# Out-projection, memory values and queries in one block, attention heads turned in place, and a shorter seam after the first squared network

## The edit

The out-projection of the mixer, the memory values and the queries become one list of 24 jobs in one block over four PSUM banks; the normalization of `h` runs beside the values, its transposes come after the fifth value job, and the queries wait for the normalized columns by semaphores. The small product of the attention bias table moves along into that block. In the attention all four scores come first, each head into a bank of its own; the probabilities are divided by their sum before they are turned, and the values are multiplied with the operands exchanged, so that the output comes out in columns and the turning block goes away. The last of the expert weights asked for ahead is asked for at the start of the out-projection after the attention rather than after the fourth score. At the seam `keep_running` goes from 14 to 8 products and the two between the row tiles go; the turned columns stay in banks 4 to 7 and are taken in the block of the first mix, two of them by VectorE and six by ScalarE.

```diff
--- before.py
+++ after.py
@@ products, products_together, hybrid_mixer @@
+                    if "vector_between" in beside:
+                        beside["vector_between"](dve, n)
...
-                    ready(pe, c)
                     for n, (p, pairs, dst, add) in enumerate(jobs):
+                        ready(pe, c, n)
...
-        self.add_rows(self.xT, 256, self.h, beside=beside, banks=7 if beside else 8)
@@ attend @@
-            p_sb = self.tmp(ctx, "probs", [P, 2, TT, SEQ])
+            p_sb = self.tmp(ctx, "probs", [P, heads, TT, SEQ])
...
-            sc = [ps[:, b, :].rearrange("p (t m) -> p t m", t=TT) for b in range(2)]
-            tp = [ps[:, 2 + b, :].rearrange("p (t m) -> p t m", t=TT) for b in range(2)]
+            sc = [ps[:, h, :].rearrange("p (t m) -> p t m", t=TT) for h in range(heads)]
+            tp = [ps[:, 4 + b, :].rearrange("p (t m) -> p t m", t=TT) for b in range(2)]
+            parts = v(0, 0).shape[1] // P
+            op = [ps[:, 6 + b, :].rearrange("p (c s) -> p c s", c=parts) for b in range(2)]
...
-                        pe.wait_ge(probs.sem, probs.at(per_tile * (h + 1)))
+                        pe.wait_ge(normed.sem, normed.at(h + 1))
...
-                    score(0)
...
+                    def values(h):
                         pe.wait_ge(pT_ready.sem, pT_ready.at(h + 1))
...
-                        for t in range(TT):
+                        for c in range(parts):
                             for m in range(TT):
-                                mm = pe.matmul(op[h % 2][t], pT[:, h % 2, m, t * P:(t + 1) * P], v(h, m), start=(m == 0), stop=(m == TT - 1))
+                                mm = pe.matmul(op[h % 2][:, c, :], v(h, m)[:, c * P:(c + 1) * P], pT[:, h % 2, m, :], start=(m == 0), stop=(m == TT - 1))
...
+                    for h in range(heads):
+                        score(h)
+                    turn(0)
+                    turn(1)
+                    for h in range(heads):
+                        values(h)
+                        if h + 2 < heads:
+                            turn(h + 2)
...
-                    exps(0)
...
+                    for h in range(3):
+                        exps(h)
+                    take(0)
+                    exps(3)
+                    for h in range(1, heads):
+                        take(h)
...
+                    def normalize(h):
+                        dve.wait_ge(probs.sem, probs.at(TT * (h + 1)))
+                        chain.link(dve.reciprocal(rden[:, h, :], den[:, h, :]))
+                        for t in range(TT):
+                            last = dve.tensor_scalar(p_sb[:, h, t, :], p_sb[:, h, t, :], rden[:, h, t:t + 1], None, ALU.mult)
+                        last.then_inc(normed.sem, 1)
+
+                    def store(h):
+                        dve.wait_ge(o_done.sem, o_done.at(h + 1))
+                        dve.tensor_copy(oT[:, parts * h:parts * (h + 1), :], op[h % 2]).then_inc(o_stored.sem, 1)
 
                     maximum(0)
                     maximum(1)
+                    normalize(0)
+                    maximum(2)
+                    normalize(1)
+                    maximum(3)
+                    normalize(2)
+                    normalize(3)
...
-                        chain.link(dve.reciprocal(rden[:, h, :], den[:, h, :]))
-                        dve.wait_ge(o_done.sem, o_done.at(h + 1))
-                        for t in range(TT):
-                            last = dve.tensor_scalar(o_rows[:, t, h * dh:(h + 1) * dh], op[h % 2][t], rden[:, h, t:t + 1], None, ALU.mult)
-                        last.then_inc(o_stored.sem, 1)
+                        store(h)
@@ norm_beside and turn_only are removed; new: @@
+    def rows_values_queries(self, l, memory_g, v, qT, bias_work):
+        OUT, VALUES = 8, 8
+        first_value, first_query = OUT, OUT + VALUES
+        TURN_AT = first_value + 4
+        x, h, rows = self.xT, self.h, self.spare_rows
+        gain = f"norm_x_g{l}"
+        by_vector, by_scalar = self.sig("late_by_vector"), self.sig("late_by_scalar")
+        scaled, turned, rstd = self.rows_scaled, self.turned, self.rstd_ready
+        with ExitStack() as ctx:
+            junk = self.tmp(ctx, "junk", [P, D])
+            stat = self.tmp(ctx, "stat", [P, 3, TT])
+            jobs = self.rows_jobs(x, 0, h, True) + self.rows_jobs(memory_g, 4, v, False)
+            for p in range(4):
+                jobs += self.cols_jobs(x, 8 + p, 2, qT, 2 * p)
+            def sync(sp):
+                if bias_work:
+                    bias_work["sync"](sp)
+            def operand(pe, n, c):
+                if n == first_query:
+                    who = by_scalar if c & 2 else by_vector
+                    pe.wait_ge(who.sem, who.at(2 * (c // 4) + c % 2 + 1))
+            def tensor(pe, n):
+                if bias_work:
+                    bias_work["tensor"](pe, n)
+                if n == TURN_AT:
+                    pe.wait_ge(scaled.sem, scaled.at(TT))
+                    for c in range(KC):
+                        for t in range(TT):
+                            last = pe.transpose(self.turned_cols(c, 4)[:, t * P:(t + 1) * P], rows[:, t, c * P:(c + 1) * P], self.ident[:])
+                        last.then_inc(turned.sem, 1)
+            def scalar_first(act):
+                act.wait_ge(self.evac_dve.sem, self.evac_dve.at(OUT))
+                for t in range(TT):
+                    self.square_rows(act, junk, h[:, t, :], stat, t)
+            def scalar_between(act, n):
+                if n == TURN_AT - 1:
+                    for c in (2, 3, 6, 7):
+                        act.wait_ge(turned.sem, turned.at((c | 1) + 1))
+                        act.activation(x[:, c, :], self.turned_cols(c, 4), ACT.Copy, scale=self.col(gain, c)).then_inc(by_scalar.sem, 1)
+            def gpsimd(pool):
+                for t in range(TT):
+                    self.rstd_of_rows(pool, stat, t)
+            def vector_between(dve, n):
+                if bias_work:
+                    bias_work["vector"](dve, n)
+                if n == first_value:
                     for t in range(TT):
+                        dve.wait_ge(rstd.sem, rstd.at(t + 1))
+                        dve.tensor_scalar(rows[:, t, :], h[:, t, :], stat[:, 2, t:t + 1], None, ALU.mult).then_inc(scaled.sem, 1)
+                if n == TURN_AT:
+                    for c in (0, 1, 4, 5):
+                        dve.wait_ge(turned.sem, turned.at((c | 1) + 1))
+                        dve.tensor_scalar(x[:, c, :], self.turned_cols(c, 4), self.col(gain, c), None, ALU.mult).then_inc(by_vector.sem, 1)
+            self.products(jobs, banks=4, beside={"sync": sync, "operand": operand, "tensor": tensor, "scalar_first": scalar_first, "scalar_between": scalar_between,
+                                                 "gpsimd": gpsimd, "vector_between": vector_between})
+        for signal, n in ((self.squares_summed, TT), (self.pool_step, TT), (rstd, TT), (scaled, TT), (turned, KC), (by_vector, KC // 2), (by_scalar, KC // 2)):
+            signal.over(n)
@@ cross_attention @@
-            with ExitStack() as inner:
-
-                work, close = self.norm_beside(inner, self.h, self.xT, f"norm_x_g{l}", 8, rows=self.spare_rows)
-                self.add_rows(memory_g, 256, v, add=False, beside=work)
-                close()
-            jobs = []
-            for p in range(4):
-                jobs += self.cols_jobs(self.xT, p, 2, qT, 2 * p)
-            self.products(jobs)
-            o = self.spare_rows
-            self.attend(XH, o, XD ** -0.5,
+            self.rows_values_queries(l, memory_g, v, qT, bias_work)
+            self.attend(XH, self.xT, XD ** -0.5,
                         lambda h, t: [qT[:, 2 * h + c, t * P:(t + 1) * P] for c in range(2)],
                         lambda h: [kT[:, 2 * h + c, :] for c in range(2)],
                         lambda h, m: v[:, m, h * XD:(h + 1) * XD], ahead=ahead)
-            self.turn_only(o, self.xT)
-        self.add_rows(self.xT, 256, self.h)
+        self.add_rows(self.xT, self.h, sync=self.expert_ahead_rest if l else None)
@@ square_ffn @@
-                        self.take_turned_scalar(act, turn_gain, xT)
...
-                        self.keep_running(pe, 14, 2)
-                        self.turn_scaled(pe, dst, 2)
+                        self.keep_running(pe, 8, 2)
+                        self.turn_scaled(pe, dst, 0, 4)
...
-                        self.take_turned_vector(dve, turn_gain, xT)
@@ expert_ahead_gate @@
-        sp.wait_ge(self.scores_done.sem, self.scores_done.at(4))
-        self.load_expert_ahead(sp, 0, 0, slice(0, 1), second)
+    def expert_ahead_rest(self, sp):
+        self.load_expert_ahead(sp, 0, 0, slice(0, 1), slice(E_WIDE, 2 * E_WIDE))
@@ Rwkv.project @@
+            def take_first(act):
+                for c in range(2, KC):
+                    act.wait_ge(m.turned.sem, m.turned.at((c | 1) + 1))
```

(130 more changed lines are left out.)

29 lines of the change are left out of this document (9 added, 20 removed).

## What the kernel has to compute

```python
def memory_cross_attention(xn, memn, w_xq, w_xkv, w_xo):
    q = (xn @ w_xq).reshape(b, s, X_HEADS, X_HEAD_DIM)         # 4 heads of 256
    k, v = jnp.split(memn @ w_xkv, 2, axis=-1)                 # keys and values of the memory
    scores = jnp.einsum("bshd,bmhd->bhsm", q, k) * (X_HEAD_DIM ** -0.5)
    o = jnp.einsum("bhsm,bmhd->bshd", jax.nn.softmax(scores, axis=-1), v)
    return o.reshape(b, s, D_MODEL) @ w_xo

# first stack, for each layer
h = h + hybrid_mixer(rmsnorm(h, norm_mix_g), ...)              # ends with y @ w_mix_out
h = h + memory_cross_attention(rmsnorm(h, norm_x_g), rmsnorm(mem, norm_mem_g), ...)
h = h + (moe_swiglu if layer else swiglu)(rmsnorm(h, norm_ffn_g), ...)

# second stack, from the first squared network on
u = jnp.square(jax.nn.relu(u @ mlp_w1)) @ mlp_w2
h = h + rms_norm(u, g[3])
u = rms_norm(h, next_g[0])                                     # input of the recurrent mixer
# there: mix(c) = u + (shifted forward - u) * mu_prev[c] + (shifted back - u) * mu_next[c]; r = mix(0) @ w_r
```

## The kernel as it stood

| | |
|---|---|
| median of 3 executions | 2639.92 us (2639.78 to 2643.19) |
| the profiled execution | 2641.74 us, span of its profile 2640.0 us |
| TensorE matmuls (PE) | 2520.1 us busy, 95% of the span |
| TensorE weight loads (PEld) | 2150.8 us, 81% |
| VectorE (DVE) | 1019.0 us, 39% |
| ScalarE (ACT) | 447.3 us, 17% |
| GpSimd (POOL) | 150.5 us, 6% |
| DMA | 571.34 MB, mean 216 GB/s |
| granted clock of TensorE | 0.991 of full speed in the mean |

### Its profile

One profiled execution on the slowest core, in us unless ns is written; L12 is line 12 of the kernel. 1 busy time (PEld: TensorE's weight loads), 2 busy tenths in 40 slices (PEclk: granted clock), 3 DMA queues, 4 the chain that ended last, 5 costly groups with the idle time before them and its releaser, 6 DMA issues. The chain is left out here.

```text
span 2640.0 us, 79406 instructions
## 1 busy us (share of the span) xinstructions
PE 2520.1 (95%) x35771; PEld 2150.8 (81%) x35771; DVE 1019.0 (39%) x2499; ACT 447.3 (17%) x1047; POOL 150.5 (6%) x205
## 2 busy tenths in 40 slices
PE   8999999999979999999999999899999999999998
PEld 7888887788869999999999898677768678878775
DVE  4611545371120110110101102456663477775676
ACT  2101100111123332000000001410010444443000
POOL 0100000010013222000000000000000000000000
PEclk9999999999989999999999999999999999999999
DMA  7534444554559999999999999426653000020443
GB/s 231 161 128 128 160 159 128 179 175 135 204 206 407 407 408 406 375 407 407 407 408 407 407 407 310 129 69 202 219 189 128 3 7 7 7 69 17 168 162 124
DMA packets 290151, 571.34 MB, mean 216 GB/s; under 512 B 17678, under 2 KB 180500, under 8 KB 290020
## 3 DMA queue, kind: packets, MB, share of 16 engines
q1 hardware_dynamic: 290020, 569.49, 59.2%
HBM read 568.37 MB, written 5.28 MB: 217 GB/s over the span
## 5 line engine op out<-in xcount | busy, mean ns | idle before, releaser
L2503 PE MATMUL ps<-xg,ring 128*64 128x80 f32 x14336 | 510.8, 233 | 5.0 <-issue 1.9
L2503 PEld LDWEIGHTS ps<-xg,ring 128*64 128x64 f32 x14336 | 501.8, 137 | 11.9 <-DMA ring<-in_moe_w_up_dram 5.4
L2624 DVE TENSOR_TENSOR hidden<-acted,ps 128x320 f32<-128x320 f32 x64 | 28.5, 446 | 666.1 <-PE ps L2503 666.1
L2519 PE MATMUL ps<-hidden,expert_down 128*64 128x80 f32 x7168 | 258.3, 233 | 11.4 <-DMA expert_down<-in_moe_w_down_dram 4.7
L2519 PEld LDWEIGHTS ps<-hidden,expert_down 128*64 128x64 f32 x7168 | 251.5, 137 | 16.0 <-issue 8.4
L697 PE MATMUL ps<-xT,ring 128*128 128x256 f32 (+1 forms) x848 | 191.6, 387 | 7.5 <-PEq L671 4.5
L697 PEld LDWEIGHTS ps<-xT,ring 128*128 128x128 f32 (+1 forms) x848 | 157.5, 188 | 38.7 <-issue 8.7
L697 PE MATMUL ps<-ring,xT 128*128 128x256 f32 (+1 forms) x800 | 164.9, 367 | 3.8 <-PEq L1450 2.0
L697 PEld LDWEIGHTS ps<-ring,xT 128*128 128x128 f32 x800 | 144.4, 190 | 23.8 <-issue 5.8
L1913 PEld LDWEIGHTS ps<-xT,ring 128*128 128x128 f32 x720 | 86.8, 192 | 17.1 <-DVE made L2032 8.9
L2561 ACT ACTIVATE ring<-second 128x1792 f32<-128x1792 f32 x44 | 74.7, 1699 | 151.2 <-PE ps L2503 151.0
(11 more groups left out here) (519 smaller groups left out, 3690.6 us busy)
## 6 DMA issues: line engine op xcount, KB each, us to landing
expert_down<-in_moe_w_down_dram SPq DMA_DIRECT2D x96, 1024.0 KB, 16.9
ring<-in_moe_w_gate_dram SPq DMA_DIRECT2D x84, 896.0 KB, 16.1
ring<-in_moe_w_up_dram SPq DMA_DIRECT2D x84, 896.0 KB, 16.6
ring<-in_mlp_w_dram SPq DMA_DIRECT2D x64, 1024.0 KB, 5.6
second<-in_moe_w_gate_dram SPq DMA_DIRECT2D x22, 1792.0 KB, 14.4
second<-in_moe_w_up_dram SPq DMA_DIRECT2D x22, 1792.0 KB, 16.0
ring<-in_w_xkv_dram SPq DMA_DIRECT2D x16, 1024.0 KB, 5.4
expert_down<-in_moe_w_down_dram SPq DMA_DIRECT2D x32, 512.0 KB, 16.3
```

Of the source, the lines that this page charges most:

```text
L2503: mm = pe.matmul(bank[b][o:o + HEAD, at, :], w[:, c, f * P + o:f * P + o + HEAD], xg[:, p * E_STEP + c, :], start=(p == 0 and c == 0 and a ...
L2519: mm = pe.matmul(yT[c // 4][o:o + HEAD, c % 4, :], w[:, j, c * P + o:c * P + o + HEAD], hidden[:, f, :], start=False, stop=False, skip_gro ...
L2624: dve.tensor_tensor(hidden[:, part, :], acted[:, part, :], src, ALU.mult).then_inc(hidden_ready, 1)
```

## On the chip

The kernel now needs 0.73% less time.

The changed kernel takes 2622.41 us (median of 4 runs, 2621.56 to 2624.39) against 2641.56 us (median of 4, 2639.78 to 2644.70): a ratio of 0.9927 with a 95% interval of 0.9910 to 0.9945, about 19 us less. The profiled execution took 2621.56 us, its span is 2619.7 us, 20.3 us under the one before.

A forecast was written before the change was run, and what follows sets the result against it. TensorE, busy for 95% of the span, was taken to bound the time; savings of 3.7 + 3.2 + 6 + 4.8 - 0.5 summed to 17.2 us, giving 2622.5 us, range 2617 to 2630.

The forecast's parts named there:

- The single block ends the waits at its joints: Out-projection, values and queries of both cross-attentions: normalization hides behind value products, joint waits nearly all go, 3.7 and 3.2 us.
- Heads turned in place: Attention of both layers: output transposes and one of two waits disappear, 3 us in each layer, 6 us together.
- half a microsecond for the normalization in front: Attention: probabilities normalized before they are turned, mostly covered by four score products; 0 to 0.5 us lost per layer.
- The seam, 4.8 us: Seam: eight fillers hold no tiles up, first product starts near 1967.4 instead of 1972.25, 4.8 us won.
- Nothing counted for the expert weights asked for later: Expert weights' load: asked for later, they still find an occupied queue, so no gain or loss was counted.
- The way to slower: Seam: fewer fillers let the granted clock fall, 128 products run at half speed, 2651 us; chance of slower 0.03.
- A brief fall: Seam, granted clock falling only briefly with fewer fillers: would cost only a few microseconds.
- the long one: Seam, granted clock falling throughout the 128 products, some 28 us of work: they run at half speed, giving 2651 us.

## Afterwards

### Why the prediction was right

The kernel became 19 us faster because TensorE, which works for 95% of the span, no longer waits at the joints of the cross-attention blocks (9.4 us in the traces, 1.7 of them through a clock that had fallen in the profiled execution of before), no longer turns the attention's output in a block of its own (6.8 us), and at the seam after the first squared network no longer runs fillers past the moment the rows are ready, nor waits for the turned columns to be taken before the block ends (5.9 us). Together 22.15 us in the two traces; 0.97 us comes back in the routing of layer 1 and 0.9 us in stretches whose code is the same, which is within the scatter of the executions.

The prediction, 2622.5 us, met the 2622.41 us of the median. Its mechanisms were the ones that acted, each shown by a kernel with that part alone or taken back; that the time fits to 0.1 us is partly luck:

- *The single block ends the waits at its joints, 6.9 us.* With this part alone in the kernel before, layer 0 became 5.82 us shorter and layer 1 3.63 us, and the time 2632.3 us, about 9 us less. The four waits at the joints (6.81 us) went, as forecast: the normalization does hide behind the value products. Two things were missing. One is the clock: in the trace of before the first layer's queries took 29.55 us behind their 2.23 us wait, at 0.60 and 0.81 of full speed at first, and 27.79 us without the wait. The other is the overlap of neighbouring groups of products, which start 0.16 or 0.17 us before the end of the group in front once no joint lies between them, 0.7 us at four joints.
- *Heads turned in place, 3 us a layer less up to half a microsecond for the normalization in front.* From the first score to the out-projection both layers went from 20.83 to 17.44 us, 3.39 us each. The half microsecond was not lost: from the first score to the end of the last value product it is 16.32 us (213.81 to 230.13 in layer 0) where it was 16.54. Four scores in a row leave VectorE the time to divide the probabilities: TensorE has no wait in front of their transposes.
- *The seam, 4.8 us.* It gave 5.93. From the ready second tile to the first mixing product the forecast had 5.4 us, and it took 4.33. The block of the first mix began 0.45 us after the last transpose (1948.03 to 1948.48), not about a microsecond; that wait had been read from blocks that end with a copy out of PSUM, and here no copy is left at the end. Copies and mixing then took 2.7 us where the forecast had 3.3. With 14 fillers and all else changed the seam was 3.14 us longer, so the six fillers are the larger half; the two other parts of the seam's change were not separated.
- *Nothing counted for the expert weights asked for later.* That hid two things of opposite sign. With these weights asked for early in the changed kernel, their issue kept the attention's block open until 693.15 and layer 1 took 2.74 us more, 1.05 by the wait and 1.69 by the clock; but the routing stage was 25.27 instead of 26.36 us. The single run of it took 2622.94 us, so the two sizes are known from the traces only. In the 6.6 us before the first expert product the granted clock was 0.50 with the late load and 0.73 with the early one, and at the start of the stage the router's products took 4.38 against 3.86 us; why the clock falls sooner and returns later is not settled.
- *The way to slower, a clock that falls at the seam with fewer fillers.* It did not happen: with eight fillers the granted clock is 1.00 at the seam. With none it fell to 0.50 to 0.55 for the 16 transposes and was back for the products; that cost 1.03 us. A brief fall is cheap, as the prediction also said; the long one that it priced at 28 us did not come even without fillers.

The sum of the terms was 17.2 us, that of the traces 22.15 less what came back. The forecast time was reached so exactly because two misses cancel: the terms were too small, and the count began at 2639.9 us, while the kernel before took 2641.4 to 2641.6 us as a median in the later measurements. The gain was 19 us, a little more than forecast.

### What to carry to other kernels

Where one engine sets the time, look at each of its waits that ends at a block's entry: the wait is the tail of copies on the other engines plus some 0.4 us (0.35 to 0.45 us from the end of the last copy, or of the last product where no copy follows, at the joints of the cross-attention and at the seam), and merging blocks removes both as long as there are independent products to cover the work that stood between them. Filler products should end before the operand they bridge to is ready: compare the two times (here the fillers ended 2.5 us too late, and cutting six of them was worth 3.1 us). A queue that issues transfers is one of the engines that a block waits for, so a shorter block may need its loads moved behind it.

### What the hardware showed unexpectedly

- A wait of TensorE of about 2 us is sometimes followed by a lower clock, in kernels and places that are otherwise the same: two of four waits of 2.23 us in two traces were followed by 128 matmuls in 29.55 us instead of 27.86, and so was one of 2.17 us; one of 2.07 us was not. One of four waits of 1.97 us in the second stack was followed by 32 matmuls in 8.83 us instead of 7.14. The loss was 1.69 us each time, and it moved from layer 0 to layer 1 between two kernels whose blocks there were the same. A wait of 2.90 us, before the first block of the first stack's second layer, was followed by a clock of 0.50 in six of the eight traces and of 1.00 in the other two. So a single profile can differ from the next by such events, and a difference of 1.7 us between two of them has to be looked for in the clock first.
- After 9.94 us of idling the clock was at its lower level for the next 3.6 us of work only.
- One issue of a 1.8 MB transfer held its queue for 4.76 us while the transfers before it were still under way, and held every engine at the block's end with it. Asked for at 692.08, after the block, in place of 688.39, the same issue held the queue for 1.60 us.
